# Three blocks on one core: the orders of ScalarE and VectorE around the leading projections, and gates summed in 256 columns

## The chip, the cores and the metric

The kernel runs on one core of a Trainium2 chip. The metric is the device time in microseconds, the median of several runs. Durations in the text come from one profiled execution; its times run from the start of its span.

## What is computed

256 tokens of width 1024 go through an even block (a gated recurrence and a retention), an odd block (an mLSTM with two gates for each head), an MLP after each of them, and a last block (a gated delta rule and an attention). Cut to what the change touches:

```python
def sq_relu_mlp(h, w1, w2):
    return jnp.square(jax.nn.relu(h @ w1)) @ w2

def odd_mixer(h, w_in, conv_w, conv_b, gate_b, ml_norm_g, w_out):
    p = (h @ w_in).astype(jnp.float32)
    qk, v, og, ig_pre, fg_pre = jnp.split(p, splits, axis=-1)
    qk = causal_conv_silu(qk, conv_w, conv_b)
    ...
    ig = soft_cap(ig_pre + gb[0])
    lf = jax.nn.log_sigmoid(soft_cap(fg_pre + gb[1]))
    ...

def gated_delta_rule_chunked(q, k, v, g, beta):
    g = jnp.cumsum(g.astype(f32).reshape(b, h, n, c), axis=-1)
    decay = jnp.exp(jnp.where(causal, g[..., :, None] - g[..., None, :], -jnp.inf))
    ...
```

`soft_cap(z)` is 15 tanh(z / 15); `mlstm_scan` sums `lf` over the tokens of a chunk. In the last block g is a negative exponential of `a_log` times a softplus of gate columns plus `dt_bias`, and a sigmoid of the other four gate columns gives beta.

## The kernel before

All matrices are float32. A product x w is made of three TensorE passes over parts that add up: hi(w) hi(x), hi(w) lo(x) and lo(w) hi(x). The weights come in 150 tiles of 128 x 2048 (1 MB), in one fixed order, into five buffers `raw`. For each tile ScalarE casts `raw` to `w_hi` (a ring of four), and VectorE writes the difference to `w_lo`, in place of `raw`. A tile's buffers are free when TensorE has used it (`tile_used`). The activations lie turned, features on partitions, as `h_both` with both parts.

Each engine has its own program, written out by hand in the order in which it runs; they meet by counting semaphores (`after` waits for the next count). In ScalarE's and VectorE's programs `split_until(n)` casts, or takes the difference of, all tiles before n that are not yet done; `past(name, 2)` is the tile number two tiles behind the tiles of `name`, `ahead(name)` is `split_until(past(name, 3))`. So a call to these says where in the engine's queue the next tiles stand. The tiles named `ada` need no cast; VectorE sums them as they come.

Projections write one of two pairs of banks, `lin`, in turn, and `acc` takes sums. A projection opens its pair when what lay there two projections ago has been copied out (`freed`). The first projection of a stage, the lead, is computed with tokens on partitions, in `acc`, while the second half of the activations is still being made: `up0_0` and `up1_0` in the MLPs, `mq` in the odd block, `dk` in the last. Then ScalarE copies it out (`lead_out`), scaled with the root mean square of its token where the norm is folded in, and TensorE turns it (`lead_turned`). `broadcast_r` turns those scales into a row over all partitions.

The places that the prediction walks through:

- **Odd block.** TensorE: lead `mq`, `gates` (the high and the low part of 8 gate columns, 16 in all, times both parts of h: 512 columns), `broadcast_r`, `lead_turned_in_pair`, `gates_turned` (the sums become columns by four small matmuls), `mk`, `mv0` with `gate_sums` (running sums of the log gate) between its halves, `mv1`, `mrow`, the scores, `mo0`. VectorE: gates, `conv("mq")`, the logarithm (`rest_of_log1p`, 15 small operations in a chain), and, when TensorE has the running sums, L2325; then mk and `conv("mk")`, the decay weights, and so on. ScalarE copies `mv1` out (L1652) after the exponential of the weights.
- **MLP.** `up_0` is copied out and turned back; then `f_hi` (ScalarE) and `f_lo` (VectorE) are the two parts of its square. TensorE runs `up_1` meanwhile and then the first sum, `down_0`, over `f_hi` and `f_lo`.
- **Last block.** TensorE: lead `dk`, the second token half of `dz`, the turned lead, `gates`, `dz` again, `gates_turned`, `dq` first half, `sum_squares` (L1109), `dq` second half with `decay_turned` (L1023) inside it, `inverse_lengths` (L793), `dv`. VectorE: `conv("dk")`, gates, logarithm, `lengths`, the sums of the decay, `conv("dq")`. `project_feature_major` can call a function `between` its matmuls.

Of the kernel before, what the change touches and what calls it, by code (L numbers as in the profile page):

```python
# [24 lines left out]
P = 128  # L25
T = 256
TT = T // P
# [213 lines left out]
def build(nc, weights, cols, rows, const, const_even, masks, x_in, out, stop=None):  # L241
    with ExitStack() as ctx:
# [295 lines left out]
        def _(pe):  # L538
# [16 lines left out]
            def project_feature_major(name, halves=(0, 1), between=None):  # L555
# [3 lines left out]
                for i in halves:  # L559
                    n = FIRST[name] + i  # L560
                    hi = high_tile(n)
                    for b in range(2):
                        for k in range(DC):
                            w = slice(k * 256 + b * P, k * 256 + (b + 1) * P)
                            o = pair(name)[:, (2 * i + b) * T:(2 * i + b + 1) * T]
                            h = chunk(k)
                            pe.matmul(o, hi[:, w], h[0], start=b == 0 and k == 0, stop=False)  # L567
                            pe.matmul(o, hi[:, w], h[1], start=False, stop=False)  # L568
                            if between and b == 1 and k == 3:
                                between()  # L570
# [119 lines left out]
            def gates():  # L690

                after(wg_ready)
                for k in range(DC):
                    mm = pe.matmul(acc[0:16, 1536:2048], h_hi[:, 8, 16 * k:16 * (k + 1)], h_both[:, k, :, :].rearrange("p a t -> p (a t)"),
                                   start=k == 0, stop=k == DC - 1)
                mm.then_inc(gates_done, 1)

            def gates_turned():

                after(gate_rows)  # L700
                for t in range(TT):
                    o = acc[:, GATE_ACC["z"] + 8 * t:GATE_ACC["z"] + 8 * t + 8]
                    pe.matmul(o, arena[0:16, CROSS + t * P:CROSS + (t + 1) * P], const_of("two", 16), start=True, stop=False)
                    mm = pe.matmul(o, arena[0:8, CROSS + T + t * P:CROSS + T + (t + 1) * P], ident[0:8, 0:8], start=False, stop=True)
                mm.then_inc(gates_summed, 1)
# [67 lines left out]
            def last_lead():  # L773
# [13 lines left out]
                lead_turned_in_pair("dk")  # L787
                gates()
                project_token_major("dz", (1,), (1,))
                gates_turned()  # L790
# [342 lines left out]
            fill("dq", 0)  # L1133
            sum_squares("sqk")
            project_feature_major("dq", (1,), decay_turned)
# [208 lines left out]
        def _(act):  # L1344
# [128 lines left out]
            def gate_rows_out():  # L1473
                after(gates_done)
                act.copy(arena[0:16, CROSS:CROSS + 512], acc[0:16, 1536:2048]).then_inc(gate_rows, 1)
# [26 lines left out]
            def mlp(l):  # L1502
# [3 lines left out]
                ahead(f"up{l}_0")  # L1506
# [148 lines left out]
            split_until(past("mq", 2))  # L1655
            lead_out("mq", 0, ACT.Copy)
            lead_out("mq", 1, ACT.Copy)
            gate_rows_out()
            ahead("mq")
# [7 lines left out]
            split_until(LAST["mq"] + 5)  # L1667
            conv_silu(O_AT["q"], ("convb", 0))
            ahead("mk")
# [40 lines left out]
            copy_out("dk", at("pre"), splits=False)  # L1710
            split_until(LAST["dz"] + 2)
            gate_rows_out()
            copy_out("dz", at("z"), ACT.Silu, False)
# [4 lines left out]
            after(z_gate)  # L1718
            act.activation(by_tile(stat[:, 128:136]), by_tile(gate("z", 16))[:, :, 0:4], ACT.Sigmoid)
            act.activation(gate("ealog", 4), col("alog", 0, 4), ACT.Exp)  # L1720
            after(abs_ready)
            act.activation(gate("e"), gate("mag"), ACT.Exp, scale=-1.0).then_inc(exp_ready, 1)
            split_until(LAST["dq"] + 2)
# [100 lines left out]
        def _(dve):  # L1824
# [394 lines left out]
            def mlp(l):  # L2219
                ahead(f"up{l}_0")  # L2220
                every = arena[:, LEAD["r"]:LEAD["r"] + T].rearrange("p (o t) -> p o t", o=1).to_broadcast([P, 4, T])
                for i in range(8):
# [19 lines left out]
                    if i > 0:  # L2242
# [4 lines left out]
                                      ALU.subtract).then_inc(f_ready, 1)  # L2247
                    if ada_summed(l, i - 2):
# [72 lines left out]
            conv("mq", O_AT["pre"], O_AT["q"], "convw", 0)  # L2321
            rest_of_log1p()
            dve.engine_nop().then_inc(sp_ready, 1)
            after(cum_done)
# [85 lines left out]
            split_until(LAST["dq"] + 1)  # L2410
# [6 lines left out]
            def lengths(reads):  # L2417
# [4 lines left out]
                dve.engine_nop().then_inc(ms_ready, 1)  # L2422
                after(sd_ready)
                dve.reciprocal(stat[:, 0:8], stat[:, 32:40]).then_inc(length_ready, 1)

            def normalised(dst, scale):
# [3 lines left out]
            lengths(2)  # L2430
            after(crow_done)
            link(dve.tensor_tensor_scan(srow(7), const_of("reset", H), acc[0:H, GATE_ACC["row"]:GATE_ACC["row"] + T], 0.0,
                                        ALU.mult, ALU.add))
            g, less, whole, rest = (srow(i).rearrange("p (t a m) -> p t a m", t=TT, a=2) for i in (7, 8, 9, 2))

            def end(a):
                return g[:, :, a, 63:64].to_broadcast([H, TT, 64])
            dve.tensor_tensor(less[:, :, 0, :], g[:, :, 0, :], end(0), ALU.subtract)
            dve.tensor_copy(less[:, :, 1, :], g[:, :, 1, :])
            dve.tensor_copy(whole[:, :, 0, :], g[:, :, 0, :])  # L2440
            link(dve.tensor_tensor(whole[:, :, 1, :], g[:, :, 1, :], end(0), ALU.add))
            for a in range(2):
                ins = dve.tensor_tensor(rest[:, :, a, :], end(1), less[:, :, a, :], ALU.subtract)
            ins.then_inc(rows_ready, 1)
            split_until(LAST["dq"] + 2)
# [5 lines left out]
            link(dve.tensor_tensor(stat[:, 136:140], stat[:, 124:128], stat[:, 132:136], ALU.mult))  # L2451
            lengths(4)
# [187 lines left out]
```

## Time and profile before

| | us |
|---|---|
| median of 3 runs (lowest, highest) | 902.26 (902.0, 903.86) |
| profiled execution, its time | 902.16 |
| its span | 900.4 |
| VectorE busy, ScalarE busy, GpSimd busy | 650.0, 498.8, 31.2 |

A timeline row gives the start and the duration in microseconds, then engine, line, operation, what it writes and reads, how many follow each other, and in brackets for how long the engine had been idle before it and which instruction ended that. Matmuls overlap, so a row of sixteen lasts longer than the distance to the next row; that distance is what they cost.

### The profile page before, as it was taken

Reading aid. Unit: us, or ns where it says so; the run is one execution under the profiler, and the core shown is the slowest. Engines: PE = TensorE matmul, PEld = TensorE weight load, DVE = VectorE, ACT = ScalarE, POOL = GpSimd, SP = SyncE. Lnnn points to the kernel's source line nnn. Section 1 sums busy time; section 2 is a strip of 40 time slices with the busy share of each in tenths; the row PEclk is TensorE's granted clock in tenths of the full one; section 3 lists DMA queues with packets and bytes.
Section 4 is the critical chain, followed back from the end, with each engine's and each line's share of the span. In section 5 each row is a group of like instructions: output and inputs, shape, how many; then the busy total and the mean of one; then the engine's idle time right before and its main releaser. Section 6 shows DMA issues by size and latency. Waiting matters only on the chain.

```text
span 900.4 us, 13334 instructions
## 1 busy us (share of the span) xinstructions
PE 888.8 (99%) x5612; PEld 757.2 (84%) x5612; DVE 650.0 (72%) x789; ACT 498.8 (55%) x671; POOL 31.2 (3%) x25
## 2 busy tenths in 40 slices
PE   9999999999999999999999999999999999999997
PEld 6989888888888888798888888888778998887885
DVE  6898746569777777689576977777668795556655
ACT  7865456465444453756567444445557783356624
POOL 0000000000000000000000000000000083000000
PEclk9999999999999999999999999999999999999999
DMA  9744444366666664544346566666336344234331
GB/s 361 266 142 151 177 140 140 140 236 214 242 231 241 229 242 165 206 146 146 135 141 253 216 243 228 242 243 234 141 127 226 139 141 142 99 112 149 138 135 47
DMA packets 24156, 165.40 MB, mean 184 GB/s; under 512 B 2689, under 2 KB 2945, under 8 KB 4897
## 3 DMA queue, kind: packets, MB, share of 16 engines
q1 hardware_dynamic: 22608, 159.73, 49.3%
q0 software_dynamic: 1056, 4.34, 1.3%
q8 instruction: 44, 0.72, 0.3%
q10 hardware_dynamic: 432, 0.49, 0.2%
q14 instruction: 16, 0.12, 0.0%
HBM read 163.50 MB, written 1.05 MB: 183 GB/s over the span
## 4 chain that ended last, share of the span: by engine, by line
PE 92%; ACT 3%; DVE 3%; DMA 1%; issue 1%; DVEq 0%; ACTq 0%
PE acc L627 29%; PE lin L588 11%; PE lin L609 7%; PE lin L616 7%; PE lin L610 7%; PE lin L593 6%; PE lin L575 3%; PE lin L567 3%; PE lin L568 3%; PE acc L836 1%; DVE w_lo L1859 1%; ACT w_hi L1363 1%; PE acc L719 1%; PE acc L720 1%; PE acc L729 1%; PE lin L672 1%
## 5 line engine op out<-in xcount | busy, mean ns | idle before, releaser
L1859 DVE TENSOR_TENSOR w_lo<-raw,w_hi 128x2048 fp32r<-128x2048 f32 x137 | 318.9, 2338 | 130.8 <-ACT w_hi L1363 130.0
L1363 ACT CAST w_hi<-raw 128x2048 fp32r<-128x2048 f32 x137 | 260.3, 1907 | 148.3 <-DMA raw<-in_weights 92.7
L627 PE MATMUL acc<-w_hi,f_hi 128*128 128x512 f32 x288 | 113.3, 393 | 0.4 <-issue 0.4
L627 PE MATMUL acc<-w_hi,f_lo 128*128 128x512 f32 x288 | 112.3, 390 | 0.0
L609 PE MATMUL lin<-w_hi,h_both 128*128 128x512 f32 x272 | 109.3, 402 | 0.1
L588 PE MATMUL lin<-h_both,w_hi 128*128 128x512 f32 x448 | 106.7, 390 | 0.0
L610 PE MATMUL lin<-w_hi,h_both 128*128 128x512 f32 x272 | 106.3, 391 | 0.0
L588 PEld LDWEIGHTS lin<-h_both,w_hi 128*128 128x128 f32 x448 | 83.2, 188 | 16.7
L627 PE MATMUL acc<-w_lo,f_hi 128*128 128x512 f32 x288 | 79.1, 390 | 0.3 <-DVE w_lo L1859 0.3
L616 PE MATMUL lin<-w_lo,h_both 128*128 128x512 f32 x272 | 68.0, 390 | 0.2 <-DVE w_lo L1859 0.2
L567 PE MATMUL lin<-h_both,w_hi 128*128 128x256 f32 x272 | 67.2, 287 | 0.4 <-ACT arena L1579 0.4
L568 PE MATMUL lin<-h_both,w_hi 128*128 128x256 f32 x272 | 66.0, 283 | 0.0
L627 PEld LDWEIGHTS acc<-w_lo,f_hi 128*128 128x128 f32 x288 | 54.0, 188 | 12.0 <-DVE w_lo L1859 0.7
L627 PEld LDWEIGHTS acc<-w_hi,f_hi 128*128 128x128 f32 x288 | 54.1, 188 | 11.5 <-issue 0.7
L627 PEld LDWEIGHTS acc<-w_hi,f_lo 128*128 128x128 f32 x288 | 54.1, 188 | 10.6
L609 PEld LDWEIGHTS lin<-w_hi,h_both 128*128 128x128 f32 x272 | 51.1, 188 | 11.9 <-issue 0.7
L616 PEld LDWEIGHTS lin<-w_lo,h_both 128*128 128x128 f32 x272 | 51.0, 188 | 11.2 <-DVE w_lo L1859 0.6
L610 PEld LDWEIGHTS lin<-w_hi,h_both 128*128 128x128 f32 x272 | 51.1, 188 | 10.0
L593 PEld LDWEIGHTS lin<-h_both,w_lo 128*128 128x128 f32 x448 | 57.4, 191 | 2.2
L627 PE MATMUL acc<-w_hi,h_both 128*128 128x512 f32 x224 | 58.1, 393 | 0.0
L593 PE MATMUL lin<-h_both,w_lo 128*128 128x256 f32 x448 | 58.1, 283 | 0.0
L567 PEld LDWEIGHTS lin<-h_both,w_hi 128*128 128x128 f32 x272 | 52.1, 191 | 0.8 <-ACT arena L1579 0.5
(368 smaller groups left out, 1224.6 us busy)
## 6 DMA issues: line engine op xcount, KB each, us to landing
raw<-in_weights SPq DMA_DIRECT2D x149, 1024.0 KB, 4.8
rowbuf<-in_rows POOLq DMA_DIRECT2D x6, 512.0 KB, 4.0
x<-in_x_in SPq DMA_DIRECT2D x2, 512.0 KB, 4.4
raw<-in_weights SPq DMA_DIRECT2D x2, 512.0 KB, 6.9
arena<-in_const_even POOLq DMA_DIRECT2D x1, 1024.0 KB, 11.7
out<-x SPq DMA_DIRECT2D x3, 256.0 KB, 2.1
cst<-in_const SPq DMA_DIRECT2D x1, 580.0 KB, 8.2
out<-x ACTq DMA_DIRECT2D x1, 256.0 KB, 2.1
```

What stands on the lines that cost most here:

```text
L567: pe.matmul(o, hi[:, w], h[0], start=b == 0 and k == 0, stop=False)
L568: pe.matmul(o, hi[:, w], h[1], start=False, stop=False)
L575: mm = pe.matmul(pair(name)[:, (2 * i + b) * T:(2 * i + b + 1) * T], lo[:, w], chunk(k)[0], start=False, stop=b == 1 and k == DC - 1)
L588: pe.matmul(pair(out)[:, b * 512:(b + 1) * 512], hi[:, k * 256 + b * P:k * 256 + (b + 1) * P], h_both[:, k, :, :].rearrange("p a t -> p (a ...
L593: mm = pe.matmul(pair(out)[:, b * 512:b * 512 + T], lo[:, k * 256 + b * P:k * 256 + (b + 1) * P], h_hi[:, k, :], start=False, stop=k == DC ...
L609: pe.matmul(o, h[0], hi[:, w], start=i == 0 and k == 0, stop=False)
L610: pe.matmul(o, h[1], hi[:, w], start=False, stop=False)
L616: mm = pe.matmul(pair(name)[:, t * 512:(t + 1) * 512], chunk(4 * i + k)[0][:, t * P:(t + 1) * P], lo[:, k * 512:(k + 1) * 512], start=Fals ...
L627: return pe.matmul(acc[:, at:at + 512], part_of(2 * j + k)[i][:, t * P:(t + 1) * P], w[:, k * 1024 + c * 512:k * 1024 + (c + 1) * 512], st ...
L672: mm = pe.transpose(pair(name)[:, at:at + P], src(first + 4 * i + c, t), ident)
L1363: act.copy(w_hi[:, o % SPLIT, :], raw[:, j % RAW, :]).then_inc(hi_done, 1)
L1859: dve.tensor_tensor(w_lo[:, j % RAW, :], r, hi.bitcast(F32), ALU.subtract).then_inc(tile_split, 1)
```

## The change

It alters nothing of what is computed except how the gates are summed (the product of the two low parts is now in the sum).

- Both places: `gates` makes sixteen matmuls of 256 columns in place of eight of 512: both parts of h are summed in the same columns, so that the copy (`gate_rows_out`) is 16 x 256 and `gates_turned` has two matmuls in place of four.
- Odd block, ScalarE: the cast of the second tile of `mk` moves behind the lead's two copies and the gates' copy; `ahead("mk")` moves ahead of a Silu. VectorE: the logarithm stands ahead of `conv("mq")`.
- MLP: the cast of the tile `down_0` needs first moves behind `f_hi` on ScalarE, its difference behind `f_lo` on VectorE.
- Last block, TensorE: `gates` follows `dz`; `gates_turned` moves into the first half of `dq`, and `decay_turned` stands one step of k later in its second half. ScalarE: the Silu of `dz` moves ahead of a cast and the gates' copy, the exponential ahead of the sigmoid. VectorE: the differences of three tiles stand later, and a reciprocal stands behind the sums of the decay.

A function between the matmuls of a projection:

```diff
-            def project_feature_major(name, halves=(0, 1), between=None):
+            def project_feature_major(name, halves=(0, 1), between=None, behind=3):
...
-                            if between and b == 1 and k == 3:
+                            if between and b == 1 and k == behind:
                                 between()
```

TensorE, the gates' sums and how they become columns:

```diff
-                    mm = pe.matmul(acc[0:16, 1536:2048], h_hi[:, 8, 16 * k:16 * (k + 1)], h_both[:, k, :, :].rearrange("p a t -> p (a t)"),
-                                   start=k == 0, stop=k == DC - 1)
+                    w = h_hi[:, 8, 16 * k:16 * (k + 1)]
+                    pe.matmul(acc[0:16, 1536:1536 + T], w, h_hi[:, k, :], start=k == 0, stop=False)
+                    mm = pe.matmul(acc[0:16, 1536:1536 + T], w, h_lo[:, k, :], start=False, stop=k == DC - 1)
...
-                    pe.matmul(o, arena[0:16, CROSS + t * P:CROSS + (t + 1) * P], const_of("two", 16), start=True, stop=False)
-                    mm = pe.matmul(o, arena[0:8, CROSS + T + t * P:CROSS + T + (t + 1) * P], ident[0:8, 0:8], start=False, stop=True)
+                    mm = pe.matmul(o, arena[0:16, CROSS + t * P:CROSS + (t + 1) * P], const_of("two", 16), start=True, stop=True)
```

TensorE, the lead of the last block and dq:

```diff
                 lead_turned_in_pair("dk")
+                project_token_major("dz", (1,), (1,))
                 gates()
-                project_token_major("dz", (1,), (1,))
-                gates_turned()
...
             last_lead()
-            fill("dq", 0)
+            project_feature_major("dq", (0,), gates_turned)
             sum_squares("sqk")
-            project_feature_major("dq", (1,), decay_turned)
+            project_feature_major("dq", (1,), decay_turned, 4)
```

ScalarE, the gates' copy, the MLP and the odd block:

```diff
-                act.copy(arena[0:16, CROSS:CROSS + 512], acc[0:16, 1536:2048]).then_inc(gate_rows, 1)
+                act.copy(arena[0:16, CROSS:CROSS + T], acc[0:16, 1536:1536 + T]).then_inc(gate_rows, 1)
...
                 lead_out(f"up{l}_0", 1, ACT.Relu)
-                ahead(f"up{l}_0")
                 all_partitions_out()
...
-            split_until(past("mq", 2))
             lead_out("mq", 0, ACT.Copy)
             lead_out("mq", 1, ACT.Copy)
             gate_rows_out()
+            split_until(past("mq", 2))
             ahead("mq")
...
+            ahead("mk")
             conv_silu(O_AT["q"], ("convb", 0))
-            ahead("mk")
```

ScalarE, the last block:

```diff
             copy_out("dk", at("pre"), splits=False)
+            copy_out("dz", at("z"), ACT.Silu, False)
             split_until(LAST["dz"] + 2)
             gate_rows_out()
-            copy_out("dz", at("z"), ACT.Silu, False)
             split_until(LAST["dq"] + 1)
...
-            after(z_gate)
-            act.activation(by_tile(stat[:, 128:136]), by_tile(gate("z", 16))[:, :, 0:4], ACT.Sigmoid)
             act.activation(gate("ealog", 4), col("alog", 0, 4), ACT.Exp)
             after(abs_ready)
             act.activation(gate("e"), gate("mag"), ACT.Exp, scale=-1.0).then_inc(exp_ready, 1)
+            after(z_gate)
+            act.activation(by_tile(stat[:, 128:136]), by_tile(gate("z", 16))[:, :, 0:4], ACT.Sigmoid)
```

VectorE, the MLP and the odd block:

```diff
             def mlp(l):
-                ahead(f"up{l}_0")
+                split_until(past(f"up{l}_0", 2) + 1)
...
+                    if i == 0:
+                        ahead(name)
...
-            conv("mq", O_AT["pre"], O_AT["q"], "convw", 0)
             rest_of_log1p()
             dve.engine_nop().then_inc(sp_ready, 1)
+            conv("mq", O_AT["pre"], O_AT["q"], "convw", 0)
```

VectorE, the last block:

```diff
             split_until(LAST["dz"] + 2)
-            split_until(LAST["dq"] + 1)
             rest_of_log1p()
...
-            def lengths(reads):
+            def lengths(reads, meanwhile=lambda: None):
...
                 dve.engine_nop().then_inc(ms_ready, 1)
+                meanwhile()
                 after(sd_ready)
                 dve.reciprocal(stat[:, 0:8], stat[:, 32:40]).then_inc(length_ready, 1)
...
-            lengths(2)
-            after(crow_done)
...
+            def decay_sums():
+                after(crow_done)
...
-            split_until(LAST["dq"] + 2)
+            lengths(2, decay_sums)
+            split_until(LAST["dq"] + 1)
             conv("dq", S_AT["pre"] + 1024, S_AT["q"], "convd", 0)
...
+            split_until(LAST["dq"] + 2)
             lengths(4)
```

ScalarE in the lead of the odd block before: L1470 (L1469 after) is the lead's copy, the copy of 16 rows is the gates', CAST is a weight tile, the copy of 128 x 256 is the broadcast scales.

```order
L1363 CAST w_hi<-raw 128x2048
L1470 ACTIVATE arena<-acc,stat 128x512 x2
L1475 COPY arena<-acc 16x512
L1363 CAST w_hi<-raw 128x2048
L1479 COPY arena<-acc 128x256
L1662 ACT_TABLE_LOAD
```

ScalarE at the same place after the change:

```order
L1469 ACTIVATE arena<-acc,stat 128x512 x2
L1474 COPY arena<-acc 16x256
L1362 CAST w_hi<-raw 128x2048 x2
L1478 COPY arena<-acc 128x256
L1660 ACT_TABLE_LOAD
```

The cast that stood ahead of the lead's copies stands behind the gates' copy, together with the next one.

VectorE in the odd block, from the gates' magnitude (L2308), before: the three rows of L2284 and L2282 are the convolution of mq, the rows on `gat` from L2293 on are the logarithm.

```order
L2308 SCALAR_TENSOR_TENSOR gat<-gat 128x8
L2282 TENSOR_SCALAR arena<-arena,colbuf 128x256 x4
L2284 SCALAR_TENSOR_TENSOR arena<-arena,colbuf 128x255 x4
L2284 SCALAR_TENSOR_TENSOR arena<-arena,colbuf 128x254 x4
L2284 SCALAR_TENSOR_TENSOR arena<-arena,colbuf 128x253 x4
L2293 TENSOR_SCALAR gat<-gat 128x8
L2294 RECIPROCAL gat<-gat 128x8
L2295 TENSOR_TENSOR gat<-gat 128x8
L2296 TENSOR_TENSOR gat<-gat 128x8
L2297 TENSOR_SCALAR gat<-gat 128x8
L2299 SCALAR_TENSOR_TENSOR gat<-gat 128x8 x7
L2300 SCALAR_TENSOR_TENSOR gat<-gat 128x8
```

VectorE at the same place after the change:

```order
L2308 SCALAR_TENSOR_TENSOR gat<-gat 128x8
L2293 TENSOR_SCALAR gat<-gat 128x8
L2294 RECIPROCAL gat<-gat 128x8
L2295 TENSOR_TENSOR gat<-gat 128x8
L2296 TENSOR_TENSOR gat<-gat 128x8
L2297 TENSOR_SCALAR gat<-gat 128x8
L2299 SCALAR_TENSOR_TENSOR gat<-gat 128x8 x7
L2300 SCALAR_TENSOR_TENSOR gat<-gat 128x8
L2301 TENSOR_SCALAR gat<-gat 128x8
L2302 SCALAR_TENSOR_TENSOR gat<-gat 128x8
L2322 ISA
L2282 TENSOR_SCALAR arena<-arena,colbuf 128x256 x4
```

The whole logarithm stands ahead of the convolution; the ISA row is the signal that TensorE's running sums wait for.

ScalarE in the last block, before, from the cast of dq's second tile on, and below it after the change, from the Silu of dz on: `arena<-lin` of 128 x 1024 is that Silu, the copy of 16 rows is the gates', `stat<-gat` is the sigmoid, `gat<-colbuf` and `gat<-gat` are the exponentials.

```order
L1363 CAST w_hi<-raw 128x2048
L1475 COPY arena<-acc 16x512
L1579 ACT_TABLE_LOAD
L1579 ACTIVATE arena<-lin 128x1024
L1363 CAST w_hi<-raw 128x2048
L1642 ACTIVATE arena<-arena 128x256 x4
L1717 ACTIVATE arena<-arena 128x1024
L1719 ACT_TABLE_LOAD
L1719 ACTIVATE stat<-gat 128x8
L1720 ACT_TABLE_LOAD
L1720 ACTIVATE gat<-colbuf 128x4
L1722 ACTIVATE gat<-gat 128x8
```

ScalarE at the same place after the change:

```order
L1577 ACT_TABLE_LOAD
L1577 ACTIVATE arena<-lin 128x1024
L1362 CAST w_hi<-raw 128x2048
L1474 COPY arena<-acc 16x256
L1362 CAST w_hi<-raw 128x2048
L1640 ACTIVATE arena<-arena 128x256 x4
L1715 ACTIVATE arena<-arena 128x1024
L1716 ACT_TABLE_LOAD
L1716 ACTIVATE gat<-colbuf 128x4
L1718 ACTIVATE gat<-gat 128x8
L1720 ACT_TABLE_LOAD
```

The Silu of dz moved ahead of the cast and the gates' copy, and both exponentials ahead of the sigmoid and its table load.

## Rows read from the trace of the kernel before

**Rows 1.** The page's part 1: busy us, share, instructions.

```profile
PE 888.8 (99%) x5612; PEld 757.2 (84%) x5612; DVE 650.0 (72%) x789; ACT 498.8 (55%) x671; POOL 31.2 (3%) x25
```

**Rows 2.** The longest of the ten waits of TensorE: us in total, times, longest.

```profile
PE lin L815 <- ACT arena L1470: 1.5, 1, 1.5
```

**Rows 3.** Timeline of TensorE, lead of the odd block: start, us, engine, line, operation, out<-in, [idle<-releaser].

```profile
376.10 2.01 PE L694 MATMUL acc<-h_both 128*16 128x512 f32 x8
...
379.81 1.07 PE L815 MATMUL lin<-cst,arena 128*128 128x128 f32 x8 [1.48 <-ACT arena L1470]
380.81 0.38 PE L703 MATMUL acc<-cst,arena 16*128 16x8 f32 x2
...
381.80 0.39 PE L567 MATMUL lin<-h_both,w_hi 128*128 128x256 f32 x1
```

**Rows 4.** Timeline of ScalarE, same stretch.

```profile
376.62 1.89 ACT L1363 CAST w_hi<-raw 128x2048 fp32r<-128x2048 f32 x1
378.41 1.26 ACT L1470 ACTIVATE arena<-acc,stat 128x512 f32<-128x512 f32 x2
...
385.58 0.20 ACT L1665 ACTIVATE gat<-gat 128x8 f32<-128x8 f32 x1
```

**Rows 5.** Timeline of VectorE, same stretch and after.

```profile
381.96 2.29 DVE L1859 TENSOR_TENSOR w_lo<-raw,w_hi 128x2048 fp32r<-128x2048 f32 x1 [1.05 <-ACT w_hi L1363]
...
385.72 1.14 DVE L2282 TENSOR_SCALAR arena<-arena,colbuf 128x256 f32<-128x256 f32 x4 [0.54 <-ACT arena L1579]
...
391.88 0.16 DVE L2293 TENSOR_SCALAR gat<-gat 128x8 f32<-128x8 f32 x1
...
396.91 0.17 DVE L2325 COPY gat<-acc 128x8 f32<-128x8 f32 x1 [2.01 <-PE acc L1017]
```

**Rows 6.** Timelines of ScalarE, then TensorE, where projection mo0 begins.

```profile
418.16 1.25 ACT L1652 ACTIVATE arena<-lin,stat 128x512 f32<-128x512 f32 x2
...
420.04 0.48 PE L609 MATMUL lin<-w_hi,h_both 128*128 128x512 f32 x1
```

**Rows 7.** Timelines of TensorE, ScalarE, VectorE at the first MLP's first sum.

```profile
197.51 2.07 PE L593 MATMUL lin<-h_both,w_lo 128*128 128x256 f32 x16
199.42 0.38 PE L793 MATMUL acc<-cst,stat 128*128 128x128 f32 x2
...
204.19 2.07 PE L593 MATMUL lin<-h_both,w_lo 128*128 128x256 f32 x16
206.46 0.47 PE L627 MATMUL acc<-w_hi,f_hi 128*128 128x512 f32 x1 [0.20 <-issue]
...
202.08 1.06 ACT L1523 ACTIVATE f_hi<-arena 128x1024 fp32r<-128x1024 f32 x1
...
205.13 1.23 DVE L2246 TENSOR_TENSOR f_lo<-arena,f_hi 128x1024 fp32r<-128x1024 f32 x1
```

**Rows 8.** Timeline of TensorE, lead of the last block and projection dq.

```profile
681.31 0.38 PE L703 MATMUL acc<-cst,arena 16*128 16x8 f32 x2
...
682.80 0.39 PE L567 MATMUL lin<-h_both,w_hi 128*128 128x256 f32 x1 [0.44 <-ACT arena L1579]
...
688.75 1.10 PE L1109 MATMUL acc<-cst,arena 128*64 128x1 f32 x32
...
693.32 0.38 PE L1023 MATMUL acc<-cst,gat 128*4 128x128 f32 x2 [0.41 <-DVE gat L2413]
...
696.41 1.03 PE L793 MATMUL acc<-cst,stat 128*128 128x128 f32 x8
```

**Rows 9.** Timeline of ScalarE, same stretch.

```profile
681.73 1.02 ACT L1579 ACTIVATE arena<-lin 128x1024 f32<-128x1024 f32 x1
...
686.89 1.28 ACT L1719 ACT_TABLE_LOAD   x1
...
689.81 0.19 ACT L1722 ACTIVATE gat<-gat 128x8 f32<-128x8 f32 x1
```

**Rows 10.** Line 694 alone: durations in ns, least, median, most.

```profile
L694 PEld LDWEIGHTS acc<-h_both x16: 93/94/98, 376.0 to 678.0; 128*16 128x16 f32 x16
```

More of the change, by code:

```diff
@@ L2428, in normalised, with end @@
                 dve.scalar_tensor_tensor(at(dst), at(dst), scale, acc[:, 1024:2048], ALU.mult, ALU.mult).then_inc(l2_done, 1)
-            lengths(2)
-            after(crow_done)
[L2432 to L2444, printed above, removed]
-            split_until(LAST["dq"] + 2)
+            def decay_sums():
+                after(crow_done)
+                link(dve.tensor_tensor_scan(srow(7), const_of("reset", H), acc[0:H, GATE_ACC["row"]:GATE_ACC["row"] + T], 0.0,
+                                            ALU.mult, ALU.add))
+                g, less, whole, rest = (srow(i).rearrange("p (t a m) -> p t a m", t=TT, a=2) for i in (7, 8, 9, 2))
+                def end(a):
+                    return g[:, :, a, 63:64].to_broadcast([H, TT, 64])
+                dve.tensor_tensor(less[:, :, 0, :], g[:, :, 0, :], end(0), ALU.subtract)
+                dve.tensor_copy(less[:, :, 1, :], g[:, :, 1, :])
+                dve.tensor_copy(whole[:, :, 0, :], g[:, :, 0, :])
+                link(dve.tensor_tensor(whole[:, :, 1, :], g[:, :, 1, :], end(0), ALU.add))
+                for a in range(2):
+                    ins = dve.tensor_tensor(rest[:, :, a, :], end(1), less[:, :, a, :], ALU.subtract)
+                ins.then_inc(rows_ready, 1)
+            lengths(2, decay_sums)
+            split_until(LAST["dq"] + 1)
             conv("dq", S_AT["pre"] + 1024, S_AT["q"], "convd", 0)
```

## The prediction

> **What bounds the kernel now.** I read the page's busy times first, then the list of who waited for whom on TensorE, then the timelines of the places that the diff touches. TensorE is busy for 888.8 of 900.4 us [rows 1], so all that it waits, from the first instruction to the last, comes to under 12 us, and the longest of the ten waits in its list is 1.5 us, in the lead of the odd block [rows 2]. The change can therefore give three things only: a few short waits of TensorE, the instructions of TensorE that it removes, and what it costs in new waits. Everything else (the order on ScalarE and VectorE) counts where it makes TensorE wait or stop waiting. All numbers below are differences against the profiled execution, 902.16 us with a span of 900.4; the median of the three runs, 902.26, lies 0.1 above it.
>
> **The lead of the odd block.** On TensorE three terms. The gates' sum was eight matmuls of 512 columns, 2.01 us with the last one's end [rows 3]; it becomes sixteen of 256 columns, and sixteen matmuls of that width take 2.07 [rows 7]: +0.06. Turning the gates took four small matmuls, 380.81 to 381.80 [rows 3]; two remain: -0.50. And the wait of 1.48 before the transposes of L815 [rows 3]: ScalarE ran a cast of 1.89 (the second tile of mk) from 376.62, and only then the two scaled copies of L1470 that TensorE waits for [rows 4]. Now these take the cast's place and end some 1.3 us (their own 1.26 [rows 4]) after 376.7 to 376.9, by 378.2; TensorE was ready for L815 at 379.81 - 1.48 = 378.33. The whole wait goes. What is late next is the gates' copy, half as wide as before and behind the two copies; it is done by 378.8, before TensorE has finished the eight transposes. So mk starts 1.48 + 0.50 - 0.06 = 1.9 us earlier.
>
> Not all of this stays. The two casts now run from 378.8, and VectorE, which idled 1.05 before its second difference of this place at 381.96 [rows 5], starts the first at 380.7 and ends the second near 385.1 (2.2 each) in place of 384.2. Its gate arithmetic, and with it the exponential of L1665 [rows 4], comes 0.9 later, done near 386.7. Here the swap of logarithm and convolution decides. The logarithm runs from 391.88 to 396.91 - 2.01 = 394.90, so 3.0 us; the convolution from 385.72 to 391.88, 6.2 us [rows 5]. Now the logarithm ends at 389.7 and the convolution at 395.9, and the copy of L2325, which stood 2.01 us waiting for TensorE's running sums and began at 396.91 [rows 5], finds them done: VectorE is 1.0 earlier there. Had the order stayed, the logarithm would end at 395.8, and TensorE, 1.9 earlier, would have stood for it; that is the cover which the swap buys. Behind L2325 the order of both engines is as before, up to the copies of mv1 (L1652, 418.16, 1.25 long [rows 6]), which now end near 418.4. They free the pair that mo0 writes. TensorE began mo0 at 420.04 [rows 6] and would now begin at 418.1: it waits 0.3 and begins at 418.45. **This place gives 1.6.** Its bounds are 0.6 (VectorE no earlier than it is now, so that only the slack between the copies' old end, 419.41, and 420.04 remains) and 2.1 (no wait, and the restart after the old wait saved as well). Behind ScalarE's Silu of q, which waits for the convolution 4 us later than before, stand the casts of mv1's second and mo0's first tile; TensorE reads them some 10 and 18 us later, so they cost nothing. The moved call for tiles ahead of mk moves no cast, since those tiles are already cast there.
>
> **The MLP leads**, two of them. TensorE's last sixteen matmuls of up_1 begin at 204.19; the same sixteen at 197.51 were followed after 1.91 by the next instruction, so the first sum could begin at 206.10 but begins at 206.46 [rows 7]: 0.35 lost, because f_lo on VectorE ran until 206.36 [rows 7]. With one cast (1.89) and one difference (2.29) taken from ahead of it, ScalarE's square at 202.08 [rows 7] is no longer held by the cast but by the transposes and moves little, while VectorE gets to f_lo at about 203.1, ending near 204.3. The moved cast then ends near 204.8 and its difference near 207.1; TensorE needs them at 206.1 and, eight matmuls of 0.23 later, at 207.9. Both are covered, the second by 0.8 only. **Twice 0.35: 0.7**, bounds 0 and 0.8.
>
> **The last block.** Turning the gates stood between dz and dq, from 681.31; then dq waited 0.44 for ScalarE's Silu copy of dz and began at 682.80 [rows 8]. That copy began at 681.73 [rows 9], behind a cast and the gates' copy. Now the gates' sum (1.9) stands between dz's end and dq: it hides a copy of 1.02 [rows 9]. So dq starts at 681.3, 1.5 earlier, and pays 0.5 to 0.6 for the two matmuls inside it: L1109, at 688.75 before, comes 0.9 earlier. The gates' copy now follows the Silu and a cast; it is done near 682.8, and TensorE asks for it 24 matmuls into dq, at 684.3. VectorE gets the gates about 0.9 later than before, without harm, since the exponential bounds the logarithm: ScalarE ran a table load of 1.28 and a sigmoid ahead of it, and it ended at 690.0 [rows 9]. Both now run behind it, so it ends near 688.7 and the logarithm (3.0 and one operation more) near 692.0. TensorE reaches the turning of the decay, two matmuls later in dq than before, at 688.75 - 0.9 + (693.32 - 688.75 - 0.56) + 0.24 = 692.1, where 0.56 is the wait of 0.41 [rows 8] with its restart: the wait goes or shrinks to 0.2. From there to the transposes of L793 it took 693.32 to 696.41 [rows 8], now 0.24 less, which VectorE's sums and one reciprocal, put behind them, just fill. **This place gives 1.35**, between 0.9 (the wait stays) and 1.6. The next differences of weight tiles stand later in VectorE's queue, in stretches where it stood waiting for TensorE.
>
> Sum: 1.6 + 0.7 + 1.35 = 3.65, that is 898.5 for the profiled execution and **898.6** for a median.
>
> **A rule against it.** Line 694 loads 16 columns of weights in 94 ns [rows 10], and its eight matmuls of 512 columns still follow each other every 0.23 us [rows 3]: the loads cost nothing beside the matmuls. The Trainium skill, in "TensorE: Matmul & The Clock Gate", section "Part 3: Packing small matmuls", says that a weight load overlaps running matmuls only when its row group differs, which is not so here; by that, twice as many loads would cost twice as much. The row speaks against it, and the rule stands below as the third rival.
>
> **Rivals.** First, *the odd block gives everything back*: if VectorE's chain ends 1.6 later than I work out (one more cast ahead of the exponential is enough), mo0 starts where it did and the change gives 2.05: 900.2. For it: that chain has no idle time left in my sum. Against: the order shows no cast there. Second, *the decay in the last block comes late*: the wait in dq stays and grows by 1.3, because the logarithm and TensorE arrive within 0.1 of each other: 899.9. Third, *the loads count*: sixteen times (0.094 + 0.12) = 3.4 in place of 1.9, twice; 0.3 of the first is taken by the wait at mo0, so about 0.9 remains: 901.3. The rule quoted above is this rival's only support. Fourth, *slower*: VectorE now stands ahead of the logarithm with the convolution behind it, which used to run in that time. Every microsecond by which the exponential of the odd block is late beyond 386.7 delays mo0 by one. From 5.4 us on, two casts and a table load ahead of it, all else is used up and the kernel is slower: 904.1. ScalarE's rows show none of these there. Fifth, *nothing is given back*: no wait at mo0, none in dq: 4.5, 897.7.
>
> **How the numbers follow.** Forecast 0.70; odd block gives back 0.09; late decay 0.07; loads 0.04; slower 0.03; nothing given back 0.07. A measurement of this kernel tells about 0.2%, 1.8 us, from no change: below 900.45 is faster, above 904.1 slower. The forecast, the fifth rival, the second and half of the first, which lies close to the bound, are faster: 0.88. The loads and the other half of the first: 0.09. Slower 0.03. The range runs from the fifth rival with half a microsecond to spare, 897.1, to just above the first and second, 900.6.
>
> **What would show it.** In the profile after: no wait before the transposes in the odd lead, a wait of about 0.3 at mo0 on ScalarE's copies of mv1; no gap before the first sum of either MLP; dq starting 1.5 earlier relative to the end of dz's first part, no wait inside it for the gates, and at most 0.2 for the decay. The sixteen matmuls of the gates in about 2.0. The forecast is wrong if one of these sixteen-matmul groups takes over 3, if TensorE waits over 1 us at mo0 or for mrow ahead of it, or if it waits for the moved difference in the MLPs.

## The result

The median fell from 902.15 to 897.83 us (six runs each, 897.75 to 897.85 after); the ratio is 0.9944, with a 95% interval of 0.9931 to 0.9957. That is 0.8 us below the forecast of 898.6. The mean ratio is lower than that of the medians (0.9952), since two of the six runs of the kernel before took 903.9 and 904.9; the last section says what is known of such runs. The two profiled executions, 902.16 and 897.83, differ by 4.33, and so do their spans (900.37 and 896.04); the sum had 3.65.

TensorE's busy time and its list of waits after the change (us in total, times, longest), against [rows 1, 2]:

```profile
PE 887.4 (99%) x5620; PEld 758.1 (85%) x5620; DVE 650.1 (73%) x789; ACT 498.0 (56%) x671; POOL 31.1 (3%) x25
...
PE lin L875 <- DVE stat L2006: 1.2, 1, 1.2
PE acc L881 <- DVE arena L2012: 0.3, 1, 0.3
PE acc L627 <- DVE w_lo L1857: 0.3, 1, 0.3
```

None of the waits that the change aimed at is left; the longest now lies at the start of the program, which the change doesn't touch. Line numbers after the change differ by up to two from those before.

TensorE in the lead of the odd block and at mo0 (start, us, engine, line, operation), to be laid beside [rows 3, 6]:

```profile
375.63 0.28 PE L695 MATMUL acc<-h_both 128*16 128x256 f32 x1
...
377.45 0.38 PE L792 MATMUL acc<-cst,stat 128*128 128x128 f32 x2
377.67 1.04 PE L814 MATMUL lin<-cst,arena 128*128 128x128 f32 x8
378.63 0.61 PE L704 MATMUL acc<-cst,arena 16*128 16x8 f32 x4
379.17 0.39 PE L567 MATMUL lin<-h_both,w_hi 128*128 128x256 f32 x1
...
417.28 0.39 PE L1061 MATMUL acc<-arena 128*128 128x128 f32 x2
417.76 0.50 PE L609 MATMUL lin<-w_hi,h_both 128*128 128x512 f32 x1
```

The transposes (L814) follow without a wait, mk (L567) begins at 379.17 in place of 381.80. At mo0 stands a gap: the two matmuls ahead of it are followed after 0.48. In the kernel before, the same two were followed by mo0 (420.04 [rows 6]) after 0.15:

```profile
419.89 0.38 PE L1062 MATMUL acc<-arena 128*128 128x128 f32 x2
```

ScalarE, then VectorE, same block, beside [rows 4 to 6]:

```profile
376.16 1.25 ACT L1469 ACTIVATE arena<-acc,stat 128x512 f32<-128x512 f32 x2
377.65 0.36 ACT L1474 COPY arena<-acc 16x256 f32<-16x256 f32 x1 [0.24 <-PE acc L696]
377.92 3.71 ACT L1362 CAST w_hi<-raw 128x2048 fp32r<-128x2048 f32 x2
...
385.74 0.20 ACT L1663 ACTIVATE gat<-gat 128x8 f32<-128x8 f32 x1
...
416.45 1.25 ACT L1650 ACTIVATE arena<-lin,stat 128x512 f32<-128x512 f32 x2
```

```profile
385.97 0.17 DVE L2293 TENSOR_SCALAR gat<-gat 128x8 f32<-128x8 f32 x1 [0.63 <-ACT gat L1663]
...
389.05 1.14 DVE L2282 TENSOR_SCALAR arena<-arena,colbuf 128x256 f32<-128x256 f32 x4
390.22 5.07 DVE L2284 SCALAR_TENSOR_TENSOR arena<-arena,colbuf 128x255 f32<-128x255 f32 x12
395.21 0.16 DVE L2325 COPY gat<-acc 128x8 f32<-128x8 f32 x1
```

The copies of mv1 end at 417.70, and mo0 begins 0.06 later: that is the wait left there. L2325 stands behind the convolution without idle time.

The first MLP (TensorE) and the last block (TensorE, then VectorE and ScalarE), beside [rows 7 to 9]:

```profile
204.17 2.08 PE L593 MATMUL lin<-h_both,w_lo 128*128 128x256 f32 x16
206.08 0.40 PE L627 MATMUL acc<-w_hi,f_hi 128*128 128x512 f32 x1
...
678.59 0.28 PE L567 MATMUL lin<-h_both,w_hi 128*128 128x256 f32 x1
...
681.56 0.61 PE L704 MATMUL acc<-cst,arena 16*128 16x8 f32 x4
682.09 0.38 PE L567 MATMUL lin<-h_both,w_hi 128*128 128x256 f32 x1
...
685.15 1.10 PE L1108 MATMUL acc<-cst,arena 128*64 128x1 f32 x32
...
689.39 0.38 PE L1022 MATMUL acc<-cst,gat 128*4 128x128 f32 x2
...
692.23 1.03 PE L792 MATMUL acc<-cst,stat 128*128 128x128 f32 x8
```

```profile
688.87 0.17 DVE L2412 SCALAR_TENSOR_TENSOR gat<-gat 128x8 f32<-128x8 f32 x1
...
685.58 0.19 ACT L1718 ACTIVATE gat<-gat 128x8 f32<-128x8 f32 x1
```

How much earlier an instruction of TensorE starts after the change, and what each place gives by that:

| at | before | after | earlier by | the place gives | forecast |
|---|---|---|---|---|---|
| first MLP, second matmul of its sum | 206.76 | 206.31 | 0.45 | 0.43 | 0.35 |
| odd block, mk | 381.80 | 379.17 | 2.63 | 2.18 | 1.9 |
| odd block, mo0 | 420.04 | 417.76 | 2.28 | -0.35 | -0.3 |
| second MLP, as the first | 498.40 | 495.73 | 2.67 | 0.39 | 0.35 |
| last block, L793 | 696.41 | 692.23 | 4.18 | 1.51 | 1.35 |
| end of the span | 900.37 | 896.04 | 4.33 | 0.15 | 0 |

The last 0.15 builds up between 746 and 888, in steps of 0.03 at most, in work that the change does not touch; no run shows its cause.

### The profile page after: what moved, and what is told of

Read it like the earlier page. It is cut to its first block, busy times and chain, and to the rows that moved or that the text cites. A ratio compares the mean times of both kernels' runs of the same rounds, so it can differ in the third digit from the quotient of the medians.

```text
span 896.0 us, 13350 instructions
## 1 busy us (share of the span) xinstructions
PE 887.4 (99%) x5620; PEld 758.1 (85%) x5620; DVE 650.1 (73%) x789; ACT 498.0 (56%) x671; POOL 31.1 (3%) x25
## 3 DMA queue, kind: packets, MB, share of 16 engines
HBM read 163.50 MB, written 1.05 MB: 184 GB/s over the span
## 4 chain that ended last, share of the span: by engine, by line
PE 91%; DVE 6%; ACT 2%; issue 1%; DMA 0%; DVEq 0%; ACTq 0%
PE acc L627 29%; PE lin L588 11%; PE lin L609 6%; PE lin L616 6%; PE lin L593 6%; PE lin L610 6%; PE lin L567 3%; PE lin L575 3%; PE lin L568 3%; DVE w_lo L1857 3%; PE acc L835 1%; PE acc L719 1%; PE acc L720 1%; DVE arena L2284 1%; PE acc L729 1%; PE lin L672 1%
## 5 line engine op out<-in xcount | busy, mean ns | idle before, releaser
L567 PE MATMUL lin<-h_both,w_hi 128*128 128x256 f32 x272 | 67.2, 287 | 0.0
L567 PEld LDWEIGHTS lin<-h_both,w_hi 128*128 128x128 f32 x272 | 52.1, 191 | 0.3
```

## Experiments

Two groups: parts of the change made alone in the kernel before, and parts undone in the changed one; the last four test single steps of the argument. The spans are compared by the start of the same instruction of TensorE, place by place, since the first 16 us differ by up to 0.8 from one profile to the next in the same work.

**The MLP edits alone.**

```diff
-                ahead(f"up{l}_0")
+                split_until(past(f"up{l}_0", 2) + 1)
...
+                    if i == 0:
+                        ahead(name)
...
                 lead_out(f"up{l}_0", 1, ACT.Relu)
-                ahead(f"up{l}_0")
```

> The kernel before with both edits of the MLP leads and nothing else. Theory (the places add up): the first sum of each MLP follows its projection at once, 0.37 and 0.39 us earlier as in the changed kernel, nothing is given back later: the span goes from 900.4 to about 899.65 (-0.75). Rival (given back): the moved difference makes later tiles late on VectorE, and TensorE waits elsewhere: span 900.4.

Measured: 901.31, ratio 0.9993 (0.9983 to 1.0003), span 899.3. The first sums come 0.43 and 0.40 earlier, as in the changed kernel; nothing is given back up to the last block. The places add up; the time alone, within 0.2%, could not have told it.

**VectorE's half of that alone** (the first two pieces of the diff above).

> The kernel before with only VectorE's half of the MLP edit: the difference moves behind f_lo, ScalarE's cast stays ahead of the square. Theory (the difference alone held f_lo): TensorE's first sums start as early as with both halves, -0.75, span 899.65. Rival (the cast held it too, through f_hi): the gaps of 0.2 stay in part, span 900.0 or more.

Measured: 902.13, ratio 0.9993 (0.9983 to 1.0002), span 899.7; the same steps, 0.43 and 0.40. The median tells little here: five of the ten runs took 901.1 to 901.5, five 902.8 to 903.0 (such groups are told of in the last section). TensorE in the first MLP of this kernel:

```profile
204.68 2.08 PE L593 MATMUL lin<-h_both,w_lo 128*128 128x256 f32 x16
206.59 0.40 PE L627 MATMUL acc<-w_hi,f_hi 128*128 128x512 f32 x1
```

The 1.91 between the two rows is what the sixteen matmuls cost: no gap. The difference on VectorE alone had held f_lo; moving ScalarE's cast was worth nothing.

**The narrower gates alone.**

```diff
-                    mm = pe.matmul(acc[0:16, 1536:2048], h_hi[:, 8, 16 * k:16 * (k + 1)], h_both[:, k, :, :].rearrange("p a t -> p (a t)"),
...
+                    pe.matmul(acc[0:16, 1536:1536 + T], w, h_hi[:, k, :], start=k == 0, stop=False)
+                    mm = pe.matmul(acc[0:16, 1536:1536 + T], w, h_lo[:, k, :], start=False, stop=k == DC - 1)
...
```

> The kernel before with only the sum of the gates in 256 columns and the two matmuls that it saves, in the old places. Theory: in the odd block the turning is 0.45 shorter and mo0 has 0.6 of slack, so -0.48; in the last block dq still waits for the Silu of dz, which comes only 0.2 earlier (the gates' copy 0.57 to 0.36), so -0.2. Span -0.7, to 899.7. Rival (the loads of the weights count): sixteen matmuls take 3.4 in place of 1.8, twice, the kernel becomes slower by 1 to 2 us.

Measured: 901.43, ratio 0.9984 (0.9975 to 0.9994), span 899.3; mk 0.41 earlier, with nothing given back at mo0, and dq 0.33 earlier. The rival of the loads is out. By the ratio of the means the gain is 1.4, twice what the two places give: runs as long as the longest of the kernel before, which the last section counts, are missing among the ten of this one. Where dq begins the wait grew from 0.44 [rows 8] to 0.59, as expected of work removed ahead of a wait:

```profile
680.80 0.61 PE L704 MATMUL acc<-cst,arena 16*128 16x8 f32 x4
682.00 0.39 PE L567 MATMUL lin<-h_both,w_hi 128*128 128x256 f32 x1 [0.59 <-ACT arena L1579]
```

**The orders of the odd block alone.**

```diff
-            split_until(past("mq", 2))
             lead_out("mq", 0, ACT.Copy)
...
             gate_rows_out()
+            split_until(past("mq", 2))
...
-            conv("mq", O_AT["pre"], O_AT["q"], "convw", 0)
             rest_of_log1p()
             dve.engine_nop().then_inc(sp_ready, 1)
+            conv("mq", O_AT["pre"], O_AT["q"], "convw", 0)
```

> The kernel before with only the three moves in the odd block (cast behind the lead's copies and the gates' copy, tiles ahead of the Silu, logarithm ahead of the convolution); the gates keep 512 columns. Theory (VectorE's chain up to mv1's copies sets mo0): TensorE gains 1.64 at mk, VectorE's chain about 1.0, and with the 0.57 of slack that stood at mo0 the place keeps about 1.6; so the narrower gates are worth only 0.2 more here. Span 898.8. Rival (TensorE's own time sets mo0, each part adds): the same 1.64 but no wait at mo0, and then the narrower gates would add their 0.5 in full in the changed kernel; told apart by the row at mo0 and by what L2325's start does.

Measured: 900.55, ratio 0.998 (0.997 to 0.9989), span 899.0. TensorE gains 1.68 up to the turning of the gates; at mo0 0.14 of it is lost, so 1.54 remain. L2325 begins at 396.27, in a profile that runs 0.3 late up to this block: 0.94 earlier than in [rows 5]. The copies of mv1 end at 418.78, mo0 begins at 418.84:

```profile
396.27 0.17 DVE L2325 COPY gat<-acc 128x8 f32<-128x8 f32 x1
...
417.53 1.25 ACT L1652 ACTIVATE arena<-lin,stat 128x512 f32<-128x512 f32 x2
...
418.84 0.50 PE L609 MATMUL lin<-w_hi,h_both 128*128 128x512 f32 x1
```

So VectorE's chain, by way of these copies, sets mo0. In the changed kernel this place keeps 1.83 (2.18 - 0.35); the narrower gates, worth 0.41 alone, add 0.29 here.

**The logarithm behind the convolution again**, in the changed kernel (the last three lines of the diff above, undone).

> The changed kernel with the logarithm behind the convolution again, on VectorE in the odd block. Theory (the swap buys cover): the convolution runs 385.9 to 392.0, the logarithm to 395.1; TensorE, which began the running sums at 393.54, stands until 395.2, 1.7 later; L2325 comes 0.9 later; mo0 begins at 419.1 in place of 417.76: span +1.35, 897.35. Rival (the sums come with time to spare either way): no wait, span 896.0.

Measured: 901.08, ratio 0.9974 (0.9963 to 0.9986), span 899.2: not 1.35 but 3.2 more. The wait is as expected, and so is L2325 (396.05, 0.84 later). TensorE at the running sums, and behind them:

```profile
395.18 0.39 PE L1016 MATMUL acc<-gat,cst 128*128 128x4 f32 x2 [1.47 <-DVEq L2323]
...
396.19 0.45 PE L610 MATMUL lin<-w_hi,h_both 128*128 128x512 f32 x1
396.44 0.63 PE L609 MATMUL lin<-w_hi,h_both 128*128 128x512 f32 x1
396.87 0.63 PE L610 MATMUL lin<-w_hi,h_both 128*128 128x512 f32 x1
397.30 0.63 PE L609 MATMUL lin<-w_hi,h_both 128*128 128x512 f32 x1
```

The busy time of the engines in three stretches of the same profile; the number behind POOL is the granted clock of TensorE:

```profile
395.20:396.00 0.80, 0.80 (x7) 0.80 (x8) 0.00 (x0) 0.47 (x1) 0.00 (x0) 1.00 0.03 10
396.00:400.00 4.00, 4.00 (x12) 3.15 (x12) 3.91 (x4) 0.00 (x0) 0.00 (x0) 0.57 0.01 2
400.00:401.00 1.00, 1.00 (x7) 0.71 (x7) 1.00 (x2) 0.46 (x1) 0.00 (x0) 1.00 0.00 0
```

Matmuls of 512 columns follow each other every 0.43 in place of 0.23: 1.2 GHz in place of 2.4. The wait cost 1.70, the stretch behind it 1.6, and 0.34 came back at mo0. Both theories had left the clock out. Seven of this kernel's ten runs took 900.96 to 901.54 and three 899.63 to 899.74; the granted clock over the whole run averages 0.9976 in the seven and 0.9987 in the three. So the fall does not seem to come in every run. The three lie 1.8 above the changed kernel; the wait alone, less what came back, makes 1.36.

**The cast ahead of the lead's copies again**, in the changed kernel.

```diff
+            split_until(past("mq", 2))
             lead_out("mq", 0, ACT.Copy)
...
             gate_rows_out()
-            split_until(past("mq", 2))
```

> The changed kernel with the cast ahead of the lead's copies and the gates' copy again, on ScalarE in the odd block. Theory: the transposes of the lead wait again, 1.7 with the restart; VectorE's chain, though, starts 0.6 earlier, so mo0 no longer waits for the copies of mv1 and takes back the 0.35: span +1.35, 897.35. Rival (VectorE's chain sets the end of this place alone): as that chain is earlier, the span falls below 896.0.

Measured: 899.26, ratio 0.9966 (0.9953 to 0.9979), span 897.4. The transposes come 1.71 later, mo0 takes 0.35 back, 1.36 remain, as expected. The bracket before the transposes holds 1.52 of the 1.71:

```profile
377.34 0.38 PE L792 MATMUL acc<-cst,stat 128*128 128x128 f32 x2
379.25 1.06 PE L814 MATMUL lin<-cst,arena 128*128 128x128 f32 x8 [1.52 <-ACT arena L1469]
```

**The sigmoid ahead of the exponential again**, in the last block of the changed kernel.

```diff
+            after(z_gate)
+            act.activation(by_tile(stat[:, 128:136]), by_tile(gate("z", 16))[:, :, 0:4], ACT.Sigmoid)
             act.activation(gate("ealog", 4), col("alog", 0, 4), ACT.Exp)
```

> The changed kernel with the sigmoid and its table load ahead of the exponential again, in the last block. Theory (the exponential sets the logarithm, and the logarithm TensorE's turning of the decay): the exponential ends 1.5 later, near 687.3, the logarithm near 690.5, TensorE waits 1.1 in dq and restarts: span +1.35, 897.35. Rival (other work covers it): the wait is taken up before L792, span 896.0.

Measured: 899.46, ratio 0.9968 (0.9957 to 0.998). TensorE loses 1.21 at the turning of the decay and gets none of it back; 0.4 of the span's 1.7 had been lost in the first 16 us, in work that is the same. Without this one swap on ScalarE most of the 1.51 that the last block gives is gone. What the swap or the other moves of the last block give alone was not run.

```profile
691.04 0.38 PE L1022 MATMUL acc<-cst,gat 128*4 128x128 f32 x2 [1.05 <-DVE gat L2412]
```

**The decay's turning one step of k earlier**, in the changed kernel.

```diff
-            project_feature_major("dq", (1,), decay_turned, 4)
+            project_feature_major("dq", (1,), decay_turned)
```

> The changed kernel with the decay's turning one step of k earlier in dq again, as in the kernel before. Theory (the margin there is small): the logarithm's last operation ends at 689.04, TensorE would ask at about 689.15, so it waits 0 to 0.2: span +0 to +0.2. Rival (each wait costs its restart, whatever its length): +0.3 or more.

Measured: 897.96, ratio 0.9953 (0.9938 to 0.9967), span 896.0, the instructions behind it at the same time as in the changed kernel to 0.1. With the exponential early enough the place in dq is free: this part of the change is worth nothing by itself.

**One cast ahead of the exponential of the odd block**, in the changed kernel.

```diff
+            split_until(LAST["mq"] + 4)
             after(abs_ready)
             act.activation(gate("e"), gate("mag"), ACT.Exp, scale=-1.0).then_inc(exp_ready, 1)
-            split_until(LAST["mq"] + 4)
```

> The changed kernel with one more cast (1.9) ahead of the exponential in the odd block. Theory (VectorE's chain from the exponential to the copies of mv1 has no idle time and sets mo0): the logarithm ends 1.8 later, still 2.7 ahead of the running sums, L2325 comes 1.75 later, mo0 begins 1.75 later, span 897.75. Rival (TensorE sets mo0, the chain has time to spare): span 896.0 to 896.4.

Measured: 900.04, ratio 0.997 (0.996 to 0.998). The profile ran 0.81 late up to this block; less that, the exponential is 1.78 later, L2325 1.78, mo0 1.79. TensorE met the delay at three places, not only at mo0:

```profile
398.22 0.38 PE L1022 MATMUL acc<-cst,stat 128*4 128x128 f32 x2 [0.30 <-DVE stat L2326]
...
410.63 1.09 PE L792 MATMUL lin<-cst,stat 128*128 128x128 f32 x8 [0.65 <-DVE stat L2339]
420.36 0.50 PE L609 MATMUL lin<-w_hi,h_both 128*128 128x512 f32 x1 [0.54 <-ACT arena L1650]
```

**The copies of mv1 ahead of the exponential of the weights**, in the changed kernel: the wait that is left at mo0.

```diff
+            scaled_out("mv1", odd_half("v", 1))
             after(w_diff_ready)
...
             act.activation(w, w, ACT.Exp, scale=-1.0).then_inc(w_exp_ready, 1)
-            scaled_out("mv1", odd_half("v", 1))
```

> The changed kernel with the two copies of mv1 ahead of the exponential of the weights on ScalarE, where that exponential waits for VectorE and the copies only for TensorE. Theory (the wait left at mo0 is for these copies): they end near 416.4, mo0 begins at 417.4 without a wait, 0.35 earlier, and the exponential, 1.3 later, still ends ahead of L2354, which VectorE reaches at 419.42: span 895.65, time 897.5. Rival (the gain is given back at L2354 or at the next projection): span 896.0.

Measured: mo0 begins 0.14 behind the matmuls ahead of it, 0.34 earlier relative to the work before, and nothing is given back to the end. But this profile ran 0.23 late ahead of mo0, so its span is 895.9, and the median of five runs is 897.98 (897.69 to 898.14; ratio 0.9952, 0.9939 to 0.9964). By the trace the wait is gone; in the time no gain shows.

```profile
417.51 0.38 PE L1061 MATMUL acc<-arena 128*128 128x128 f32 x2
...
417.65 0.48 PE L609 MATMUL lin<-w_hi,h_both 128*128 128x512 f32 x1
```

**A second cast ahead of the lead's copies**, in the kernel before.

```diff
             split_until(past("mq", 2))
+            ahead("mq")
             lead_out("mq", 0, ACT.Copy)
...
             gate_rows_out()
-            ahead("mq")
```

> The kernel before with a second cast ahead of the lead's copies in the odd block, so that TensorE waits there for 3.3 in place of 1.48. Theory (a wait of TensorE costs its length, its restart and sometimes a stretch at the lower clock behind it): the granted clock falls to 0.5 for some 3 us behind the wait, as it did behind the wait at the running sums with the logarithm behind the convolution; the place loses 1.8 for the cast and about 1.5 for the clock, span 903.5. Rival (a wait costs its length): clock at 1.0 throughout, span 902.2.

Measured: 907.2, ratio 1.0056 (1.0042 to 1.007), span 905.9. The wait is 3.28, as both had it, and mo0 comes 5.8 later. The clock fell while TensorE stood, and stayed low longer than I expected: granted 0.71 from 380 to 381, and then

```profile
381.00:382.00 1.00, 0.40 (x2) 0.43 (x3) 1.00 (x1) 1.00 (x3) 0.00 (x0) 0.50 1.06 451
...
389.00:390.00 1.00, 1.00 (x7) 1.00 (x6) 0.96 (x3) 0.00 (x0) 0.00 (x0) 0.50 0.00 0
```

In those 10 us TensorE ran the eight transposes, eight small instructions and the first 25 matmuls of mk at 1.2 GHz: 4.0 lost to the clock, 1.8 to the wait.

**The kernel before, another profile.**

> The kernel before, unchanged, for another profile. Theory (some runs of it, those 1.5 above the others, hold a stretch at the lower clock behind TensorE's wait of 1.48 in the odd block): if the time of the profiled run is near 903.5, the granted clock is 0.5 for some 3 us behind 380. Rival: the clock falls at another place, or the time is lost elsewhere. If the time is near 902 it tells nothing.

Measured: 903.53. Against the first profile it falls behind by 1.5 between 382.3 and 385.7, in the first matmuls of mk, behind the wait (1.49 here) and the small matmuls. Nowhere else does it fall behind by 0.1, and 0.3 comes back later, at 684 and 738:

```profile
381.00:382.00 1.00, 1.00 (x9) 0.98 (x10) 0.00 (x0) 1.00 (x2) 0.00 (x0) 1.00 1.04 442
382.00:383.00 1.00, 1.00 (x6) 1.00 (x7) 0.96 (x1) 0.98 (x3) 0.00 (x0) 0.64 0.93 393
383.00:384.00 1.00, 1.00 (x6) 1.00 (x6) 1.00 (x1) 0.57 (x1) 0.00 (x0) 0.50 0.06 16
```

## What of the prediction held, and which step of it failed

The step that failed is the price of one wait, the one before the transposes of the odd lead. The prediction entered it in the term for mk with its bracket, 1.48 of the 1.9; it left the restart to the upper bound and put the clock behind the wait at nothing, without a reason. The wait kept TensorE for 1.64, and mk came 2.18 earlier. And 20 of the 61 runs of the kernel before that stand beside the experiments took 1.5 or 2.9 longer than the rest, at a lower mean clock; the one such run that was profiled lost 1.5 at half the clock, behind this wait and the small matmuls that follow it. The means of the six runs each differ by 5.0: 3.65 as summed, 0.5 by which the terms were too small, 0.15 at the end that stays open, and 0.7 from the two longer runs of the kernel before. That those two runs lost it to the clock is not shown.

Direction, places and the rest of the mechanisms held. The rows that it named are there: no wait before the transposes of the odd lead, no gap at the MLPs' sums, dq 1.5 earlier, no wait inside it, a wait of 0.35 at mo0 on the copies of mv1 (0.3 was said). The sum was 0.5 too small (3.65 against 1.83 + 0.82 + 1.51 = 4.16), and that lies in three terms.

- **Odd block, 1.6 against 1.83.** The term for mk was 1.9 and measured 2.18. The sixteen matmuls of the gates took 1.82, not 0.06 more but 0.03 less than the eight did (1.85 between row starts); and the wait was entered with its bracket, 1.48, where it kept TensorE for 1.64. I had put that restart into the upper bound alone. The wait undone by the cast's order measured 1.71 for a bracket of 1.52. VectorE's chain was 1.2 earlier, not 1.0, relative to the block's start (L2325 396.91 to 395.21, 0.47 of it from the first MLP): ScalarE's copies began at 376.16 and its casts at 377.92, where I had 378.3 (378.8 less those 0.47).
- **Last block, 1.35 against 1.51.** Up to L1109 it measured 0.93 (0.9 was said): dq 1.54 earlier, and the two turning matmuls inside it with the interrupted row cost 0.6. The rest is the wait for the decay: "goes or shrinks" was priced between the two, and it went whole. The logarithm ended at 689.04 and TensorE came at 689.39.
- **MLPs, 0.7 against 0.82**: 0.43 and 0.39. Here, too, the gap was counted to the first matmul alone, and the one behind it lost some 0.06 more.

Of the rivals, "the loads count" is out: 1.82 and not 3.4. "Gives everything back" and "late decay" did not happen; the fifth, "nothing is given back", was wrong at mo0, where 0.35 was given back, though its 4.5 is nearest to the traces and its 897.7 nearest to the median: 4.5 is the sum of the upper bounds (2.1, 0.8, 1.6), and the 2.1 holds the restart that the forecast left out. The slower rival's rate holds, 1.79 at mo0 for 1.78 of the exponential. The cover that the swap of logarithm and convolution buys was seen rightly and priced too low: without it TensorE stands 1.7 and in most runs loses another 1.5 to its clock. That loss was in no term of mine, neither there nor in the kernel before.

Not all of the change was needed: ScalarE's half of the MLP edit and the later step in dq moved nothing. The call for tiles ahead of the Silu was not undone alone.

## What to carry to other kernels

A wait of TensorE's is worth more than its bracket: take the distance between row starts around it, less that of the same instructions where nothing waits, and look at the granted clock behind it. Where two engines meet twice, the chain of the other one (here the casts, the exponential, the convolution, the copies of mv1) says how much of a gain stays; follow it to the next place where TensorE needs its result. Count work that is removed ahead of a wait as nothing until the wait itself moves.

## What the runs showed of the chip

- **The clock falls behind a wait of 1.5 us, in some runs.** Behind a wait of 1.49 (odd lead, second profile of the kernel before) and one of 1.47 (running sums, logarithm behind the convolution) the granted clock was 0.5, which is 1.2 GHz, from 382.3 to 385.7 and from 396.4 to 399.8, and that cost 1.5 and 1.6. Behind waits of 1.48 to 1.50 in three other profiles of the same lead (the kernel before, and the two with MLP edits), behind 1.52 and 1.53 at that lead with the gates summed in 256 columns, and behind 1.05 in dq, it stayed at 1.0.
- **The runs of the kernel before lie in three groups, and their clocks do, too.** Of the 61 beside the experiments, 41 took 901.6 to 902.7, 13 took 903.4 to 904.1 and seven 904.8 to 905.4. The granted clock over the whole run averages 0.9991, 0.9975 and 0.995 in these groups. The groups are 1.5 and 2.9 longer than the first by their means; a clock that is lower by 0.0016 or 0.0041 over 902 us is worth 1.4 or 3.7, by estimate, so the clock is enough to explain both. One run of the second group was seen in a profile, none of the third.
- **Such longer runs were seen only with the wait and the old sum of the gates together.** They are 28 of the 81 runs that have both (the 61, and those with MLP edits alone), none of the 15 that have the wait and gates in 256 columns (the narrower gates alone; the cast ahead again), and none of the 40 without the wait, of which one lies 0.9 above the others of its kernel at a clock of 0.999. (The kernel with the logarithm behind the convolution, which has a wait of its own, is left out of these counts.) So either edit of the odd lead ends them, as far as these runs go. What it is about the old sum is not shown, nor what decides between one run and the next.
- **Loads of 16 columns of weights cost nothing beside matmuls of 256 columns.** Each of the sixteen had its own load of 94 ns, and they followed each other every 0.114; the same width with 128-column loads takes 0.12.
